# Projection stage: first weight tile split before the token tiles, narrow weight loads issued by SyncE

## The edit

SyncE now issues the narrow loads, at the head of its program for the stage; the order and the size of these loads are unchanged. ScalarE's program begins with the high part of weight tile 0, and VectorE's with its low part; the eight token tiles follow, then weight tile 1 and the rest as before. No product, transfer or buffer is added or removed, and both layers' projections are touched alike.

```diff
         with nc.Block() as block:
             @block.sync
             def _(sp):
+                for r, c, k in low:
+                    sp.dma_start(S.w_low[:, :, r:r + k], w[:, :, c:c + k]).then_inc(low_in, 16)
+                if i > 0:
+                    sp.dma_start(S.w_low[:, :, L_VD:L_VD + 8], A.rwkv_vres_down[i - 1].rearrange("(k p) n -> p k n", p=P)).then_inc(low_in, 16)
+                for r, c, src in ups:
+                    k, m = src.shape
+                    sp.dma_start(S.w_up[r:r + k, c:c + m], src).then_inc(up_in, 16)
                 for n in range(W_SLOTS, len(chunks)):
...
             def evacuate(eng, which, op, own, split):
                 step = Steps(eng, own)
-                for n in range(PARTS):
+                for n in range(1, PARTS):
                     split(eng, n)
...
             @block.scalar
             def _(act):
-                for r, c, k in low:
-                    act.dma_start(S.w_low[:, :, r:r + k], w[:, :, c:c + k]).then_inc(low_in, 16)
-                if i > 0:
-                    act.dma_start(S.w_low[:, :, L_VD:L_VD + 8], A.rwkv_vres_down[i - 1].rearrange("(k p) n -> p k n", p=P)).then_inc(low_in, 16)
-                for r, c, src in ups:
-                    k, m = src.shape
-                    act.dma_start(S.w_up[r:r + k, c:c + m], src).then_inc(up_in, 16)
+                make_high(act, 0)
                 for k in range(KD):
                     xs.make_high(act, k, S.xT[:, k, :])
...
             @block.vector
             def _(dve):
+                make_low(dve, 0)
                 for k in range(KD):
                     xs.make_low(dve, k, S.xT[:, k, :])
```

## What the kernel has to compute

```python
for i in range(DEPTH):                      # DEPTH = 2
    w = w_in[i] if i == 0 else jnp.concatenate([w_in[i], rwkv_vres_down[i - 1]], axis=1)
    z = jnp.matmul(x, w).astype(f32)        # x: 512 tokens x 1024, w: 1024 x 3152 (+8)
    (gq, gk, gv, gg, ggk, hq, hf, hi, hg, sq, sk, sv, rz) = split_cols(z, IN_SIZES)
    ...                                     # four mixers on slices of z
    x = layer_norm(DEEPNORM_ALPHA * x + mix @ w_out[i], ln1_g[i], ln1_b[i])
    f = swiglu(...) if i % 2 == 0 else moe_swiglu(...)
    x = layer_norm(DEEPNORM_ALPHA * x + f, ln2_g[i], ln2_b[i])
    x = x + jax.nn.sigmoid(x @ ple_gate[i]) * (p[i] @ ple_proj[i])
return x
```

## Baseline

| what | value |
|---|---|
| time, median of 3 runs | 3010.91 us (3007.31 to 3013.29) |
| the profiled execution's own time | 3008.74 us |
| its span in the profile | 3006.7 us |
| TensorE busy, share of the span | 2614.9 us, 87% |
| VectorE, ScalarE busy | 1635.1 us, 1237.1 us |
| layer 0, 23.30 to 36.06 us: TensorE busy | 0.00 of 12.76 us |
| layer 0, 60 to 175 us: TensorE busy, granted clock | 114.70 of 115.00 us, 1.00 |
| layer 1, 981 to 994 us: TensorE busy | 0.00 of 13.00 us |
| layer 1, 1018 to 1133 us: TensorE busy, granted clock | 114.70 of 115.00 us, 1.00 |
| high part of the narrow columns made at | 65.8 us in layer 0, 1024.4 us in layer 1 |
| first wide weight load of layer 1 issued at | 942.75 us (the second at 977.93 us, 5.0 us to landing) |

### One profiled run, no edit

One profiled execution on the slowest core, in us unless ns is written; L12 is line 12 of the kernel. 1 busy time (PEld: TensorE's weight loads), 2 busy tenths in 40 slices (PEclk: granted clock), 3 DMA queues, 4 the chain that ended last, 5 costly groups with the idle time before them and its releaser, 6 DMA issues. The chain is left out here.

```text
span 3006.7 us, 41688 instructions
## 1 busy us (share of the span) xinstructions
PE 2614.9 (87%) x15229; PEld 2071.9 (69%) x15230; DVE 1635.1 (54%) x1977; ACT 1237.1 (41%) x1536; POOL 75.3 (3%) x93
## 2 busy tenths in 40 slices
PE   5967796999998795779779899898999998989987
PEld 5855473788774684547468777787777787877765
DVE  3147764222334225765368778695545687835455
ACT  2243422222221224342057767584333576724341
POOL 2000000000000000000000000000000100000000
PEclk8976797999999897579789999999999999989998
DMA  3200102233320220010169888795554697844540
GB/s 104 75 24 1 57 12 75 77 98 99 112 99 14 76 84 1 1 57 17 57 253 337 306 329 327 276 380 217 184 189 170 226 389 267 334 161 170 194 175 31
DMA packets 250794, 455.21 MB, mean 151 GB/s; under 512 B 26874, under 2 KB 95702, under 8 KB 249942
## 3 DMA queue, kind: packets, MB, share of 16 engines
q1 hardware_dynamic: 239206, 444.43, 41.3%
q0 software_dynamic: 1440, 5.24, 0.4%
q10 hardware_dynamic: 9808, 1.11, 0.3%
HBM read 443.41 MB, written 7.34 MB: 150 GB/s over the span
## 5 line engine op out<-in xcount | busy, mean ns | idle before, releaser
L2469 DVE TENSOR_TENSOR experts_w_lo<-expert_raw,experts_w_hi 128x1024 fp32r<-128x1024 f32 x672 | 788.8, 1220 | 186.8 <-ACT experts_w_hi L2276 173.5
L2276 ACT ACTIVATE experts_w_hi<-expert_raw 128x1024 fp32r<-128x1024 f32 x672 | 691.2, 1057 | 344.5 <-PE bank L2028 328.2
L2026 PE MATMUL bank<-experts_w_hi,experts_xg_hi 128*128 128x512 f32 x1120 | 458.7, 410 | 76.0 <-DVE experts_w_lo L2469 44.8
L2028 PE MATMUL bank<-experts_w_hi,experts_xg_lo 128*128 128x512 f32 x1120 | 448.8, 401 | 12.1 <-issue 12.1
L2027 PE MATMUL bank<-experts_w_lo,experts_xg_hi 128*128 128x512 f32 x1120 | 449.0, 401 | 0.0
L2026 PEld LDWEIGHTS bank<-experts_w_hi,experts_xg_hi 128*128 128x128 f32 x1120 | 218.0, 195 | 135.0 <-DVE experts_w_lo L2469 52.7
L2028 PEld LDWEIGHTS bank<-experts_w_hi,experts_xg_lo 128*128 128x128 f32 x1120 | 218.1, 195 | 62.0 <-issue 14.2
L2027 PEld LDWEIGHTS bank<-experts_w_lo,experts_xg_hi 128*128 128x128 f32 x1120 | 218.4, 195 | 43.9
L2026 PE MATMUL bank<-experts_w_hi,experts_hT_hi 128*128 128x512 f32 x560 | 220.7, 394 | 3.7 <-DVE experts_hT_lo L2485 3.7
L2028 PE MATMUL bank<-experts_w_hi,experts_hT_lo 128*128 128x512 f32 x560 | 218.8, 391 | 0.0
L2027 PE MATMUL bank<-experts_w_lo,experts_hT_hi 128*128 128x512 f32 x560 | 218.6, 390 | 0.0
(11 more groups left out here) (468 smaller groups left out, 3638.1 us busy)
## 6 DMA issues: line engine op xcount, KB each, us to landing
expert_raw<-moe_w_gate_in SPq DMA_DIRECT2D x112, 1024.0 KB, 7.2
expert_raw<-moe_w_up_in SPq DMA_DIRECT2D x112, 1024.0 KB, 8.0
expert_raw<-moe_w_down_in SPq DMA_DIRECT2D x112, 1024.0 KB, 8.0
ahead<-w_in_in SPq DMA_DIRECT2D x22, 1024.0 KB, 5.1
dense_raw<-ffn_w_gate_in SPq DMA_DIRECT2D x22, 512.0 KB, 4.0
dense_raw<-ffn_w_up_in SPq DMA_DIRECT2D x22, 512.0 KB, 4.0
dense_raw<-ffn_w_down_in SPq DMA_DIRECT2D x22, 512.0 KB, 3.5
ahead<-w_out_in SPq DMA_DIRECT2D x8, 512.0 KB, 5.2
```

The lines of the kernel that those rows point to most:

```text
L2026: mm(o, x_hi, w_hi[:, s, cols], start=start, stop=False)
L2028: return mm(o, x_lo, w_hi[:, s, cols], start=False, stop=stop)
L2276: f(w_hi[:, j % PARTS, :], raw[:, j // 2, (j % 2) * HP:(j % 2 + 1) * HP], ACT.Copy).then_inc(hi_ready, 1)
L2469: tt(w_lo[:, j % PARTS, :], raw[:, j // 2, (j % 2) * HP:(j % 2 + 1) * HP], w_hi[:, j % PARTS, :].bitcast(F32), ALU.subtract).then_inc(lo_r ...
```

## Forecast, written ahead of the run

TensorE was taken to bound each projection once begun, idling before its first product. Gains of 8.4 us in layer 0 and 9.9 us in layer 1, 18.3 us together, gave 2993 us, 8 in 10 between 2985 and 3002 us.

## On the chip

Run time went down by 0.84%.

| | before | after |
|---|---|---|
| time, first comparison | 3009.11 us (3006.51 to 3013.29, 4 runs) | 2984.03 us (2979.60 to 2989.46, 4 runs) |
| ratio | | 0.9916, 95% interval 0.9895 to 0.9937 |
| time, second comparison | 3012.11 us (3003.48 to 3014.40, 12 runs) | 2989.60 us (2979.39 to 2990.95, 6 runs) |
| ratio | | 0.9922, 95% interval 0.9907 to 0.9937 |
| span of the profiled execution | 3006.7 us | 2977.9 us |

The kernel is faster by 0.8%: 25 us in the first comparison; in the second, which has more runs, 22.5 us by the medians and 23.5 us by the ratio.

What follows compares the result with a forecast made beforehand.

Steps and rivals of the forecast that it cites:

- the wait: Heads of both projections: TensorE idles until weight tile 0's low part; first product 8.4 and 9.9 us earlier after the change.
- one chain: Layer 0's head: table 1.28, high weight part 1.0, low 1.2, token low part 0.6, handovers 0.3; 4.4 us after stage start.
- The slack of what moved: Projections: SyncE's issues take some 5 us, next wide load due later; narrow columns needed some 30 us after first product.
- The feared other side: Projections: wide loads land late behind SyncE's narrow ones, TensorE waits over 18 us, end about 3020 us; slower had chance 0.02.
- A loose step that held: Projection start: token tiles come every 0.6 us, faster than their three passes (first alone 0.79 us), so no gap opens.
- The low clock at the start: Start of the projections' products: low clock met before and after alike, so nothing counted for it.
- The step that failed: Whole program behind the heads: each microsecond gained at the first product moves everything, since barriers end stages; 18.3 us in sum.
- The range: Whole kernel's time: 8 in 10 between 2985 and 3002 us, around 2993 us.

Runs made afterwards that it cites:

- layer 1's first product delayed: Kernel before plus three useless high-part copies of weight tile 0 on ScalarE ahead of layer 1's token tiles; 3011.89 us, ratio 1.0006 (0.9996 to 1.0017).

## Review

### Why the forecast was right about the wait and fell short in its size

**Main cause of the gain.** TensorE used to wait at the head of both projections for operands that two other engines made in an unhelpful order, behind transfers that ScalarE issued. After the change the first product comes 4.36 us instead of 12.75 us after the start of layer 0's stage, and 3.09 us instead of 12.96 us in layer 1. That is 18.3 us, and TensorE, busy 114.70 of 115 us behind it as before, passes it on: in the first trace of each kernel VectorE's lead is 8.35 us at 60 us, 8.1 us at 900 us and 18.2 us at 1014 us. The forecast had 8.4 + 9.9 = 18.3 us for this: right to 0.1 us in each layer.

**The two parts.** With only the narrow loads moved to SyncE the first products came 10.9 us sooner, with only the first weight tile split ahead of the token tiles 7.6 us; 18.5 us against 18.3 us of both. ScalarE's issuing of small transfers was thus the larger half: 4.7 us in layer 0 and 6.2 us in layer 1 during which it couldn't compute. The forecast summed the two as one chain and gave no split.

**The slack of what moved.** The forecast said that SyncE and the narrow columns keep slack. Right: the 64 KB transfers of the narrow columns land 2.8 us after the issue from either engine, the high part of the narrow columns is made at 57.5 us in the trace after, 29.8 us behind the first product, and TensorE's longest later wait in either projection was 0.3 us. The feared other side, late wide loads, did not occur.

**A loose step that held.** The forecast said that the token tiles, one every 0.6 us, come faster than the three passes that use each, and took the 0.79 us of the first pass as its evidence. But that is the duration of one pass, and passes overlap: in the trace after they start 0.43 us apart at the low clock and 0.23 us apart at the full one. Three of them take 1.28 and then 0.68 us, against 0.61 us for a token tile's low part (4.90 / 8). The margin was thus only 0.07 us at the full clock; no gap opened (TensorE busy 23.87 of the first 23.90 us).

**The low clock at the start.** The forecast counted nothing for it, as it is met before and after alike. No difference between the kernels shows above the spread of single executions: over the first 7 us of products of layer 0 the mean granted clock was 0.75, 0.63, 0.71, 0.56 and 0.80 in five traces of the kernel before, 0.75 and 0.56 in two of the kernel after. In layer 1, VectorE gained 10.1 and 9.9 us on the first trace of before between 900 and 1014 us in the two traces of the kernel after, so there the term was at most 0.2 us.

**The step that failed.** The forecast took the rest of the program as rigid: every microsecond at the first product "should move the whole rest of the program", and no more than that, with nothing counted for the clock. The timed gain was 25.1 us in the first comparison and 23.5 us (19.0 to 28.0) in the second, not 18.3 us. The missing term, as far as it came again from trace to trace, lies in stages that the change doesn't touch. In layer 1's mixers (the gated and window heads) one low stretch of the granted clock, which lasted 47.8 us in four of five traces of the kernel before, lasted 37.5 us in both traces of the kernel after, and this is worth 3.2 to 3.3 us there. The change is not needed for it: with layer 0's projection alone changed, and layer 1's first product 13.08 us after its start as before (12.96 us), the 3.3 us were there; with nothing changed but three useless copies on ScalarE ahead of layer 1's tokens they were there as well (3.2 us); and one of five traces of the unchanged kernel has them (3.2 us). What sets the length of the low stretch, and whether the change makes the short one more likely, is not shown.

**How well the account closes.** Four of the five traces of the kernel before lack these 3.3 us, so an average of 0.8 x 3.3 = 2.6 us is to be added to the head's gain, if these executions stand for the timed ones. That is an estimate. For the five timed variants it reads:

| kernel | gain at the heads | with 2.6 us | timed gain (95%) |
|---|---|---|---|
| the change | 18.3 | 20.9 | 23.5 (19.0 to 28.0) |
| narrow loads moved alone | 10.9 | 13.5 | 14.8 (9.6 to 19.9) |
| first weight tile ahead alone | 7.6 | 10.2 | 11.4 (7.2 to 15.4) |
| both, in layer 0 only | 8.4 | 11.0 | 13.2 (9.6 to 17.2) |
| layer 1's first product delayed | -3.3 | -0.7 | -1.8 (-5.1 to 1.2) |

With the term all five lie inside their intervals; without it the first and the fourth lie outside. The timed gains of the four kernels that carry a part of the change are still 1.2 to 2.6 us above the sums, which is within the noise, but a small further effect isn't excluded. In the first pair of traces a further 7 us lay between 1300 and 2103 us (layer 1's last mixers and its first experts); the second trace of the changed kernel doesn't have them, so they are put down to that execution.

**The range.** It began at 2985 us, 8 us under the forecast. The first measured median lies 9 us under the forecast: 1.8 us are the kernel before, which came out at 3009.11 us with one more run instead of the 3010.91 us that the forecast started from; by the estimate above 2.6 us are the missing term; the other 4 to 5 us are shown by no cause, and the spread of single executions is as large. Single executions of the changed kernel lay between 2979.39 and 2990.95 us, those of the kernel before between 3002.97 and 3015.36 us over 17 runs. A median of four such runs, and a term that had been left out on the low side, needed a wider lower half. The second median of the changed kernel, 2989.60 us, lies inside; that it does and the first doesn't is luck of the draw.

**What stays open.** Whether the kernel before really meets the low stretch of 47.8 us more often than the other kernels (4 of 5 against 0 of 6 traces, one of the six with a stretch of 68.3 us), and if so by what. Just ahead of it the full clock comes back for a moment, counted from the same VectorE instruction after 14.84 to 14.89 us in the four traces with 47.8 us, after 14.57 to 14.66 us in four traces of changed kernels, all with 37.5 us. The fifth trace of the kernel before (14.79 us) and the kernel with the delayed product (14.85 us) have 37.5 us too. That is a lead, but no run moved this moment alone.

### What to carry to other kernels

Look at what an engine does between a stage's start and the first product, in program order, and put first what the first product needs; here a list of small transfers on a computing engine cost it 4.7 and 6.2 us and two operands in the wrong order another 3.6 and 4.0 us, all readable from one timeline before anything was built. Issue such loads from an engine that has nothing else to do, and check that they still land before their use. Before a difference of a few us beyond the sum is ascribed to a change, take a second and third trace of the kernel before: here its own executions differ by 3.2 us in one stage.

### What the runs showed of the hardware

Of two executions that bring the same work to the same point, one can get TensorE's full clock (2.4 GHz) back and the other stay at 1.2 GHz. After a run-up of 29.34 and 29.29 us busy in 37.5 us at clock 0.50 in two traces of the unchanged kernel, the next 10.3 us ran at 0.50 with 58 products in one and at 1.00 with 92 in the other. The Trainium skill, page "TensorE: Matmul & The Clock Gate", section "What's actually happening", says that the gate sets the clock by how busy the array has been recently. The two traces agree in the busy time of the run-up to 0.05 us and differ in the clock behind it, so this busy time alone didn't settle which level followed. The full clock that had come back for a moment just before the run-up did so 14.84 us after the same VectorE instruction in the one and 14.79 us after it in the other; whether so small a shift decides is not shown.

At the head of layer 0 the first 7 us of products ran at a mean clock of 0.75 in one trace of the changed kernel and 0.56 in another, after the same 5.68 us of idle time. Five traces of the kernel before, with 14.07 to 14.28 us of idle time, had 0.56 to 0.80, with 18 to 25 products in these 7 us. So cutting the idle time to 5.68 us did not spare the low clock at the start, and one trace of each kernel can't tell what it costs.
